# Latent attention: scores two units ahead instead of four, and the output projection's panel splits placed among the units

## The diff under test

On TensorE, `scores(u + 2)` instead of `scores(u + 4)` is issued ahead of `turn(u)`, and units 2 and 3 no longer get their scores before the loop; `values` keeps its place. On VectorE, `scale(u)` stands ahead of `top(u + 2)` instead of behind it, the copies of finished heads come three units earlier, and the low parts of panels 1 and 2 stand behind `scale(0)` and `scale(4)`. On ScalarE, `evac_aT(u)` stands ahead of `exps(u + 2)`, the high part of panel 1 ahead of `exps(0)`, and that of panel 2 behind `exps(3)`.

```diff
--- before.py
+++ after.py
@@ -841,6 +841,7 @@
                 key_roots(1)
                 for t in range(2, 20):
                     evac(t)
+                high_of("wo", 1, 1)
                 U = 2 * MLA_HEADS
 
                 def exps(u):
@@ -865,11 +866,11 @@
                 for t in range(20, 28, 2):
                     evac(t)
                 for u in range(U):
+                    evac_aT(u)
                     if u + 2 < U:
                         exps(u + 2)
-                    evac_aT(u)
-                high_of("wo", 1, 1)
-                high_of("wo", 1, 2)
+                    if u == 1:
+                        high_of("wo", 1, 2)
 
 
             for dst, name in ((bmod, "b_mod"), (norm_g, "norm_g")):
@@ -1467,21 +1468,23 @@
                                                       ri[:, u % 4, j:j + 1], None, ALU.mult)
                     ins.then_inc(ma_done, 1)
 
-                for u in range(U + 6):
+                for u in range(U + 4):
+                    if u < U:
+                        scale(u)
+                    if u == 0:
+                        low_of("wo", 1, 1)
+                    if u == 4:
+                        low_of("wo", 1, 2)
                     if u + 2 < U:
                         top(u + 2)
-                    if u < U:
-                        scale(u)
-                    if u >= 9 and u % 4 == 1:
-                        pr = (u - 9) // 4
+                    if u >= 6 and u % 4 == 2:
+                        pr = u // 4 - 1
                         bank = 6 + pr % 2
                         v.wait_ge(mpv_ready, 2 * pr + 2)
                         nc.vector.tensor_copy(h_hi[:, pr, :], ps[:, bank, 0:T]).then_inc(mo_hi, 1)
                         v.wait_ge(mo_hi, pr + 1)
                         nc.vector.tensor_tensor(h_lo[:, pr, :], ps[:, bank, 0:T],
                                                 h_hi[:, pr, :].bitcast(F32), ALU.subtract).then_inc(mo_lo, 1)
-                low_of("wo", 1, 1)
-                low_of("wo", 1, 2)
 
 
             first_norm()
@@ -1949,15 +1952,14 @@
                 pe.wait_ge(kbank_free, 2)
                 pe.wait_ge(mtr_act, 24)
                 pe.wait_ge(mtr_dve, 4)
-                scores(2)
-                scores(3)
-                for u in range(U):
-                    if u + 4 < U:
-                        scores(u + 4)
-                    turn(u)
-                    if u >= 3 and u % 2:
-                        values((u - 3) // 2)
-                values(U // 2 - 1)
+                for w in range(U // 2 + 1):
+                    for u in (2 * w, 2 * w + 1):
+                        if u + 2 < U:
+                            scores(u + 2)
+                        if u < U:
+                            turn(u)
+                    if w >= 1:
+                        values(w - 1)
 
             pe.wait_ge(pool_consts, 3)
             ffn_in(0, 0)
```

## What the kernel has to compute

```python
def softmax_f32(s, scale):
    return jax.nn.softmax(s.astype(jnp.float32) * scale, axis=-1)

def mha(q, k, v, scale):              # 16 heads, q and k of 96, v of 64
    def block(qb):                    # blocks of 128 queries
        a = softmax_f32(jnp.einsum('bqhd,bkhd->bhqk', qb, k), scale)
        return jnp.einsum('bhqk,bkhv->bqhv', a.astype(v.dtype), v)
    return sweep_query_blocks(block, q)

def mla_out(o, w_o):
    B, L = o.shape[:2]
    return o.reshape(B, L, MLA_HEADS * MLA_VD) @ w_o
```

## The kernel as it stood

| | us |
|---|---|
| median of 3 runs | 1641.28 |
| lowest and highest run | 1640.55 and 1645.2 |
| profiled execution, its own time | 1640.55 |
| its span in the profile | 1638.5 |
| TensorE matmul busy in it | 1550.9 (95%) |
| VectorE busy | 1109.5 (68%) |
| ScalarE busy | 647.6 (40%) |

### One profiled run, no edit

How to read it: one execution, slowest core, us unless ns; L and a number is a source line. 1 busy time by engine, 2 the same in 40 slices (tenths; PEclk the granted TensorE clock), 3 DMA queues, 4 the chain that set the end, 5 groups by cost and what they waited for, 6 DMA issues and landing times. The chain is left out here.

```text
span 1638.5 us, 21696 instructions
## 1 busy us (share of the span) xinstructions
PE 1550.9 (95%) x8783; PEld 1465.3 (89%) x8783; DVE 1109.5 (68%) x1796; ACT 647.6 (40%) x964; POOL 44.0 (3%) x47
## 2 busy tenths in 40 slices
PE   6999999899877999999999999998797999999999
PEld 4999999888557999999989999996685799999999
DVE  3788887778585678876667778775476867434332
ACT  4433332343364543333353333224335756333221
POOL 0000000000022000000000000000200000000000
PEclk9999999999998999999999999999899999999999
DMA  9566556523201445555445565652131023333333
GB/s 392 194 231 219 210 215 223 187 103 129 103 1 51 168 180 219 220 193 183 160 164 189 215 231 194 231 176 86 62 127 46 2 78 103 128 129 129 102 131 115
DMA packets 50562, 254.70 MB, mean 155 GB/s; under 512 B 6304, under 2 KB 8480, under 8 KB 34592
## 3 DMA queue, kind: packets, MB, share of 16 engines
q1 hardware_dynamic: 47888, 250.11, 42.2%
q10 hardware_dynamic: 2576, 3.22, 0.6%
HBM read 250.54 MB, written 2.77 MB: 155 GB/s over the span
## 5 line engine op out<-in xcount | busy, mean ns | idle before, releaser
L921 DVE TENSOR_TENSOR w_lo<-w_raw,w_hi 128x2048 fp32r<-128x2048 f32 (+2 forms) x186 | 375.8, 2021 | 233.0 <-ACT w_hi L558 231.9
L1519 PE MATMUL ps<-hx_hi,w_hi 128*128 128x384 f32 (+1 forms) x1472 | 500.3, 340 | 8.9 <-DVE hx_lo L1003 8.5
L1520 PE MATMUL ps<-hx_lo,w_hi 128*128 128x384 f32 (+1 forms) x1472 | 498.9, 339 | 0.0
L1521 PE MATMUL ps<-hx_hi,w_lo 128*128 128x384 f32 (+1 forms) x1472 | 498.8, 339 | 0.0
L558 ACT ACTIVATE w_hi<-w_raw 128x2048 fp32r<-128x2048 f32 (+2 forms) x186 | 315.9, 1699 | 440.6 <-DMA w_raw<-in_w_out 223.8
L1519 PEld LDWEIGHTS ps<-hx_hi,w_hi 128*128 128x128 f32 x1472 | 278.7, 189 | 14.5 <-DVE hx_lo L1003 13.3
L1520 PEld LDWEIGHTS ps<-hx_lo,w_hi 128*128 128x128 f32 x1472 | 278.1, 189 | 0.0
L1521 PEld LDWEIGHTS ps<-hx_hi,w_lo 128*128 128x128 f32 x1472 | 278.0, 189 | 0.0
L1521 PE MATMUL ps<-g_hi,w_lo 128*128 128x384 f32 x704 | 236.6, 336 | 0.0
L1519 PE MATMUL ps<-g_hi,w_hi 128*128 128x384 f32 x704 | 236.5, 336 | 0.0
L1520 PE MATMUL ps<-g_lo,w_hi 128*128 128x384 f32 x704 | 236.5, 336 | 0.0
(11 more groups left out here) (222 smaller groups left out, 1391.6 us busy)
## 6 DMA issues: line engine op xcount, KB each, us to landing
w_raw<-in_w_in SPq DMA_DIRECT2D x88, 1024.0 KB, 4.7
wm<-in_w_mod SPq DMA_DIRECT2D x128, 512.0 KB, 5.7
w_raw<-in_w_out SPq DMA_DIRECT2D x64, 704.0 KB, 4.1
w_raw<-in_w_qkv SPq DMA_DIRECT2D x12, 1024.0 KB, 4.7
wm_first<-in_w_mod_first SPq DMA_DIRECT2D x8, 1024.0 KB, 19.2
w_raw<-in_w_o SPq DMA_DIRECT2D x8, 1024.0 KB, 4.7
w_raw<-in_w_qup SPq DMA_DIRECT2D x8, 576.0 KB, 3.7
w_raw<-in_w_down SPq DMA_DIRECT2D x4, 1024.0 KB, 4.8
```

Source lines behind the costliest of these rows:

```text
L921: nc.vector.tensor_tensor(w_lo[:, slot, 0:width], w_raw[:, slot, 0:width], w_hi[:, slot, 0:width].bitcast(F32), ALU.subtract).then_inc(w_l ...
L1519: nc.tensor.matmul(out, l_hi, r_hi, start=first, stop=False)
L1520: nc.tensor.matmul(out, l_hi, r_lo, start=False, stop=False)
L1521: return nc.tensor.matmul(out, l_lo, r_hi, start=False, stop=last)
```

## Timing with the edit

Change in run time: +1.3%.

The changed kernel takes 1664.5 us (median of 4 runs, 1662.0 to 1667.2) against 1642.4 us before (4 runs, 1640.6 to 1645.2): 1.0134 times as long, 95% interval 1.0109 to 1.0157, or 22 us more. In the profiled executions the span went from 1638.5 to 1664.2 us.

The account below looks back on a forecast made before the run. The prediction took attention to be bound by TensorE. To 1641.3 us it added 5 for lost leads and 4.5 for splits less the credit, 1650.8 us; it predicted 1650 us, range 1643 to 1657, slower 0.75.

Parts of the forecast that it names:

- TensorE bound the attention, and nothing was to be won behind it: Attention and output projection: TensorE busy 10.00 of 10 us, none of its work goes away, moving the panel splits wins nothing.
- A chain from scores over the maximum and the scaling to the transposes: Steady attention rounds: with the lead of two TensorE idles 0.7 us in each of 8 rounds, 5 us.
- The copies were left out of the chain: Steady-round chain: scores' end 0.17 us, maximum 0.55, reciprocal and scaling about 0.77, semaphores 0.1; 1.6 us in all, without copies.
- The splits, 6.2 us before the credit below: First attention units: high parts delay by 1.2 and about 1 us, low parts by about 2 each.
- A credit of 1.5 us: Start of the attention stage: first transposes no longer wait for two more scores, about 1.5 us off the splits' cost.
- The forecast's other side: Attention: engines regain distance, steady round stays TensorE-bound, earlier first transpose about pays for splits; 1642 us, within 0.3% chance 0.19.

## Afterwards

### Why the prediction had the direction right and less than half of the size

The prediction said 1650 us in a range up to 1657; the kernel took 1664.5 us, 1.0134 times the time before. The main cause is that with scores issued only two units ahead of the transposes, everything on VectorE between a row maximum and the scaling of the unit before it stands in TensorE's way, and the change put more there. The attention stage, 32 units of which four make a round, grew by 21.7 us, from 62.9 to 84.6 us. Adding the parts one after another splits it: the lead of two with the new orders of VectorE and ScalarE 6.1 us, the copies of finished heads in their new place 7.0 us, the splits of two weight panels among the first units 8.6 us. About 1 us of this stands in the wrong part: ahead of the third unit's scores TensorE transposes keys, which is the same program in both kernels. The profiled execution of the kernel before ran it at a granted clock of 0.66, that of the kernel with lead and orders alone at 1.00 and so 0.95 us faster. At equal clock lead and orders cost about 7.0 us and the splits about 7.5. The median times of the same kernels, 1649.7, 1658.7 and 1664.5 us, lie 7.1, 15.2 and 22.1 us above the kernel before measured along with each, which makes steps of 7.1, 8.1 and 7.0 us.

**TensorE bound the attention, and nothing was to be won behind it: right.** Before the change it was busy 10.00 of 10 us. The part behind the attention took 317.6 to 317.7 us in every kernel measured, wherever the splits stood.

**A chain from scores over the maximum and the scaling to the transposes, 0.7 us for each of eight rounds, put at 5 us: right in mechanism, 0.9 us a round measured.** With lead and new orders alone the round went from 6.79 to 7.69 us. Over the six steady rounds that is 5.4 us; that it is so near the term of 5 us is partly luck, as each round cost more than forecast and fewer rounds were steady.

**The copies were left out of the chain: the step that failed.** The prediction counted maximum, reciprocal and scaling on VectorE, and not the two copies, 0.55 and 0.56 us, that the change puts between a maximum and the next scaling once a round. In busy time nothing points to them, since VectorE did 7.02 of 10 us and so looked free. But the transposes behind them waited 1.23 us, and 0.18 us with the copies back in their old place, where the kernel took 1656.1 instead of 1664.5 us. Without the splits, moving the copies made the stage 7.0 us longer; no term of the sum stood for that.

**The splits, 6.2 us before the credit below: too small, 8.6 us measured.** With the splits alone put behind the last unit the kernel took 1658.7 us. Each of the two panels is split into a high part on ScalarE and a low part on VectorE, and the waits for these four were foreseen about right, at 1.2, 2, 1 and 2 us. Measured against the kernel without the splits, TensorE waited 2.64 instead of 1.54 us behind the first high part, 2.05 instead of 0.29 behind the first low part, 0.53 instead of nothing behind the second high part and 2.08 instead of 0.29 behind the second low part: 5.2 us more in all. What was not counted is the clock, the other 3.4 us. Right behind the last wait TensorE ran for 6 us at a granted clock of 0.52, so for nearly all of it at 1.2 instead of 2.4 GHz, and four records of scores took 2.07 instead of 1.13 us. Counted from one group of value matmuls (they end a pair of units) to the next, this cost 0.7 us between the first and the second, and 1.6 us between the second and the third, which start 6.47 us apart instead of 4.85. The last 1.1 us are the key transposes ahead of the third unit's scores, at 0.66 instead of 1.00. As the kernel before had 0.66 there too, without an early split, it stays open whether these are the splits' own.

**A credit of 1.5 us, as the first transposes no longer wait for two more scores: no gain.** The stage's first values did come 1.6 us sooner with lead and orders alone, of which 0.95 are the clock in the key transposes told above and 0.7 the earlier start of the first unit's transposes. But the scores are issued all the same, later: from the value matmuls of the 13th pair of units to the projection it took 8.0 instead of 5.8 us, so 2.3 us are lost again.

The sum was 5 + 6.2 - 1.5 us, which the prediction rounded to 9.5; measured was 6.1 + 7.0 + 8.6 = 21.7 us. The forecast's other side, that the engines would regain their distance and the steady round stay bound by TensorE, came true only for the splits in the kernel with its lead of four: there the round stayed at 6.79 us, and still the stage took 6.1 us more, for what was lost while it filled.

What set the lead apart from the new orders is two runs. The changed kernel with TensorE's old program took 1653.4 us and a stage of 72.3 us, 12.3 less: the largest share that any single part gives back, as the lead of four also hides most of the copies' time (the round stays 0.43 us above 6.79, instead of 1.06 for the copies alone with the lead of two) and part of the splits' (6.1 instead of 8.6 us). The kernel before with the lead of two alone took 1716.9 us: there the scaling of a unit stands behind the maximum of the unit two further on, so each unit's transposes wait for scores just issued, the round takes 17.1 us on average, and the granted clock was 0.50 to 0.67 from 1270 to 1390 us (one run). So the new orders belong to the lead of two and soften it. The order change of ScalarE was never run by itself, and the new orders were never run with a lead of four without the moved copies and splits; how the softening divides between the two engines, and what the orders cost where the lead is four, is open. So is what the lead was shortened for, since no run shows a gain from it.

### What to carry to other kernels

When a producer's lead over its consumer is cut, write down every instruction in the program order of the engines between them, not those of the dependence alone: the unrelated copies of 1.1 us between two of them cost their full length each round, though their engine was idle for 3 of 10 us. Work that must be put in somewhere goes where the bound engine has a long stretch of its own ahead, and not into the first units, where no lead has been built up. Here, with the copies ahead of a scaling that TensorE's value matmuls and scores cover, TensorE's last wait of a round was 0.18 instead of 1.23 us and the round 7.69 instead of 8.75. Scores that are issued later are no saving; look for them at the end of the stage before booking one.

### What the hardware showed that was not expected

The waits cost more than their length where the clock fell behind them. In the changed kernel 6 us ran at 0.52 of the full clock; in the kernel before with the lead of two alone, where TensorE's matmul rows waited 41.2 us in 30 waits for the scaling, the clock was 0.50 over 30 us and 0.67 over the 90 us behind, and the stage took 140.8 us where a count at full clock had said 110. In contrast the steady rounds of the changed kernel, with waits of 0.29 and 1.23 us in each, ran at 1.00. And one and the same program, the key transposes ahead of the third unit's scores, behind the same wait of 1.54 us, ran at 0.66 in one execution and at 1.00 in others. So in these runs a price of waits counted at full clock came out too low where the clock fell, and they show no sharp line between a harmless and a costly pattern of waits.
